# One 512-column matmul over both activation parts in the long sums, the first MLP matmul and gate/up

**Profile.** One profiled execution on the slowest core, in us unless ns is written; L12 is line 12 of the kernel. 1 busy time (PEld: TensorE's weight loads), 2 busy tenths in 40 slices (PEclk: granted clock), 3 DMA queues, 4 the chain that ended last, 5 costly groups with the idle time before them and its releaser, 6 DMA issues.

```text
span 915.1 us, 18116 instructions
## 1 busy us (share of the span) xinstructions
PE 890.6 (97%) x7456; PEld 846.8 (93%) x7456; DVE 668.2 (73%) x918; ACT 512.3 (56%) x696; POOL 79.0 (9%) x56
## 2 busy tenths in 40 slices
PE   5999999899999999999999999999998999999998
PEld 3899999788888889999999999988898999999998
DVE  6878998998699987777866555545886766666642
ACT  2466756577878674436555543446567654544431
POOL 0124000000355440000000000000000000000000
PEclk9999999999999999999999999999999999999999
DMA  9764563767322237573855655544441446555650
GB/s 377 294 233 167 189 212 120 269 225 248 121 93 93 93 117 257 203 299 110 306 185 186 215 196 185 185 158 164 139 138 48 138 150 206 198 183 188 231 204 22
DMA packets 25084, 168.00 MB, mean 184 GB/s; under 512 B 2868, under 2 KB 4532, under 8 KB 5048
## 3 DMA queue, kind: packets, MB, share of 16 engines
q1 hardware_dynamic: 23760, 164.90, 51.2%
q10 hardware_dynamic: 1256, 2.12, 0.7%
HBM read 165.95 MB, written 1.06 MB: 183 GB/s over the span
## 4 chain that ended last, share of the span: by engine, by line
PE 67%; DVE 13%; ACT 9%; DMA 5%; issue 4%; POOL 0%; SPq 0%; DVEq 0%; ACTq 0%; POOLq 0%
PE bank L1867 66%; DMA raw<-w_stream 4%; DVE wlo L1110 4%; ACT whi L573 4%; DVE acc L1155 2%; DMA adas<-w_stream 1%; DVE cvt L1344 1%; ACT kw__113 L825 1%; PE bank L2140 1%; DVE eb L1435 1%; DVE hlo L1213 1%; DVE hn L1207 0%; ACT ew L792 0%; ACT prob L724 0%; DVE sslo L1471 0%
## 5 line engine op out<-in xcount | busy, mean ns | idle before, releaser
L1867 PE MATMUL bank<-hhi,whi 128*128 128x256 f32 (+1 forms) x1364 | 381.3, 281 | 1.4 <-DVE hlo L1213 0.8
L1110 DVE TENSOR_TENSOR wlo<-raw,whi 128x2048 fp32r<-128x2048 f32 (+1 forms) x130 | 299.2, 2302 | 102.9 <-ACT whi L573 100.8
L1867 PE MATMUL bank<-hlo,whi 128*128 128x256 f32 (+1 forms) x1352 | 373.5, 277 | 0.0
L1867 PE MATMUL bank<-hhi,wlo 128*128 128x256 f32 (+1 forms) x1352 | 371.9, 277 | 0.0
L573 ACT ACTIVATE whi<-raw 128x2048 fp32r<-128x2048 f32 (+1 forms) x132 | 251.0, 1901 | 97.0 <-PE bank L1867 62.9
L1867 PEld LDWEIGHTS bank<-hhi,whi 128*128 128x128 f32 (+1 forms) x1364 | 254.8, 187 | 12.1 <-issue 10.7
L1867 PEld LDWEIGHTS bank<-hlo,whi 128*128 128x128 f32 (+1 forms) x1352 | 253.7, 188 | 0.1
L1867 PEld LDWEIGHTS bank<-hhi,wlo 128*128 128x128 f32 (+1 forms) x1352 | 252.8, 188 | 0.0
L1867 PE MATMUL bank<-fhi,whi 128*128 128x256 f32 x432 | 119.2, 276 | 0.0
L1867 PE MATMUL bank<-flo,whi 128*128 128x256 f32 x432 | 119.2, 276 | 0.0
L1867 PE MATMUL bank<-fhi,wlo 128*128 128x256 f32 x432 | 119.2, 276 | 0.0
(11 more groups left out here) (298 smaller groups left out, 1310.1 us busy)
## 6 DMA issues: line engine op xcount, KB each, us to landing
raw<-w_stream SPq DMA_DIRECT2D x147, 1024.0 KB, 4.9
adas<-w_stream SPq DMA_DIRECT2D x8, 1024.0 KB, 8.7
xres<-x_t SPq DMA_DIRECT2D x1, 1024.0 KB, 10.2
out<-oute SPq DMA_DIRECT2D x8, 128.0 KB, 3.6
tabs<-tabs_in_dram ACTq DMA_DIRECT2D x1, 641.0 KB, 8.5
tabs<-tabs_in_dram ACTq DMA_DIRECT2D x1, 512.0 KB, 4.3
hankel<-bucket_rows ACTq DMA_DIRECT2D x1, 512.0 KB, 12.2
cols<-cols_in_dram ACTq DMA_DIRECT2D x1, 325.0 KB, 8.2
```

Source lines behind the costliest of these rows:

```text
L1110: nc.vector.tensor_tensor(out=wlo[:, c % RING, 0:n], in0=raw[:, r % RING, 0:n], in1=whi[:, c % RING, 0:n].bitcast(f32), op=ALU.subtract)\
L1867: return nc.tensor.matmul(out, lhsT, rhs, start=start, stop=stop)
```

**Timings so far.**

- Time, median of 3 runs: 917.57 us (915.63 to 921.11)
- Profiled execution: its own time, its span: 916.85 us, 915.1 us
- TensorE (PE) matmul, busy: 890.6 us, 97% of the span
- TensorE weight load (PEld), busy: 846.8 us, 93%
- VectorE (DVE), busy: 668.2 us, 73%
- ScalarE (ACT), busy: 512.3 us, 56%
- Granted TensorE clock: 0.998 of full speed
- Chain of work that ended last: PE 67%, DVE 13%, ACT 9%, DMA 5%, issue 4%

**Task.**

```python
# first block
merged = g_attn * (attn @ w_attn_out) + g_ssd * (ssd @ w_ssd_out)      # w_ssd_out 2048 x 1024
x  = x + gate1 * (merged @ w_o)
h2 = rms_norm(x, norm2_w) * (1.0 + scale2) + shift2
ff = jnp.square(jax.nn.relu(h2 @ w_mlp1)) @ w_mlp2                      # 1024 x 4096, 4096 x 1024
x  = x + gate2 * ff
# second block, after its attention
u  = rms_norm_2(h, norm2_w)
h  = h + (jax.nn.silu(u @ w_gate) * (u @ w_up)) @ w_down                # 1024 x 2816 twice, 2816 x 1024
```

**Modification.** In `so`, `m1`, `m2`, `gu` and `dn`, a block's `whi` is loaded once, for one matmul whose 512 columns are the hi part and the lo part side by side; `wlo` then takes the 256 hi columns as before. The sums of the lo part stand in their own 256 columns and are added to the hi sums afterwards: by ScalarE copying one half out of PSUM and VectorE adding the other (`so`, `m1`, `gu`), or by two VectorE additions (`m2`, `dn`). For `m1` and `gu`, whose chunks make two output blocks, a chunk's sums need 1024 columns, so two double banks alternate. `turned_tables` is called no more in `m1` and `gu`. In `m1`, VectorE's `split` (which makes `wlo` two chunks ahead) comes after the addition and the squaring of the current chunk.

```diff
-        uses("m1", 16, fr_done)
+        uses("m1", 16, ff_done, 2, -1)
-        uses("gu", 22, gev_done)
+        uses("gu", 22, gev_done, 2, -1)
...
             def relu_chunk(i, turn=None):
-                nc.scalar.activation(fr[:, i % 2, :], both(USE["m1"] + i), ACT.Relu).then_inc(fr_done, 1)
-                act.wait_ge(fr_done, turned(i + 1, turn))
-                nc.scalar.activation(at_block(fhi, 2 * i, 2, turn, 2 * TURN), fr[:, i % 2, :], ACT.Square)\
+                nc.scalar.activation(two_blocks(fr[:, i % 2, :]), wide_half(USE["m1"] + i, 1), ACT.Copy)\
+                  .then_inc(fr_done, 1)
+                act.wait_ge(ff_done, turned(2 * i + 2, turn, 2 * TURN))
+                nc.scalar.activation(at_block(fhi, 2 * i, 2, turn, 2 * TURN), ff[:, i % 2, :], ACT.Copy)\
                   .then_inc(fhi_done, 1)
...
             def squared_chunk(i, turn=None):
+                dve.wait_ge(fr_done, turned(i + 1, turn))
+                nc.vector.tensor_tensor(out=two_blocks(fr[:, i % 2, :]), in0=wide_half(USE["m1"] + i, 0),
+                                        in1=two_blocks(fr[:, i % 2, :]), op=ALU.add).then_inc(ff_done, 1)
+                dve.wait_ge(ff_done, turned(2 * i + 1, turn, 2 * TURN))
+                nc.vector.scalar_tensor_tensor(out=ff[:, i % 2, :], in0=fr[:, i % 2, :], scalar=0.0,
+                                               in1=fr[:, i % 2, :], op0=ALU.max, op1=ALU.mult).then_inc(ff_done, 1)
                 split(FIRST["m1"] + i + AHEAD, turn)
-                dve.wait_ge(fr_done, turned(i + 1, turn))
-                nc.vector.tensor_tensor(out=ff[:, i % 2, :], in0=fr[:, i % 2, :], in1=fr[:, i % 2, :],
-                                        op=ALU.mult).then_inc(ff_done, 1)
...
                     dve.wait_ge(gemm_done, FIRST["m2"] + i + 1)
+                    step(block_added(USE["m2"] + b, 1, b, mod[:, 40 + b:41 + b]))
+                    after()
                     add_block(USE["m2"] + b, 0, b, mod[:, 40 + b:41 + b])
...
             def gated_chunk(i, turn=None):
-                nc.vector.tensor_tensor(out=fr[:, i % 2, :].rearrange("p (a t) -> p a t", a=2),
-                                        in0=gemm_bank[(USE["gu"] + i) % 2][:, :].rearrange("p (a t) -> p a t", a=2),
-                                        in1=spread(rb2[:, :], 1, 2), op=ALU.mult).then_inc(gev_done, 1)
+                nc.vector.tensor_tensor(out=into, in0=wide_half(USE["gu"] + i, 0), in1=into, op=ALU.add)\
+                  .then_inc(gev_done, 1)
+                dve.wait_ge(gev_done, turned(2 * i + 1, turn, 2 * TURN))
+                nc.vector.tensor_tensor(out=into, in0=into, in1=spread(rb2[:, :], 1, 2), op=ALU.mult)\
+                  .then_inc(gev_done, 1)
...
+            def parted(c, i, bank, at, hi, both, start, stop):
+                w = slice(i * P, (i + 1) * P)
+                mm(bank[:, :].rearrange("p (a t) -> p a t", a=2), whi[:, c % RING, w], both, start, False)
+                return mm(bank[:, at:at + T], wlo[:, c % RING, w], hi, False, stop)
...
+            def first_parted_pair(name, made, before):
+                c, u = FIRST[name], USE[name]
+                arrived(c)
+                bank_free(u)
+                bank_free(u + 1)
+                for kb in range(KD):
+                    pe.wait_ge(made, before + kb + 1)
+                    for m in range(2):
+                        last = parted(c, m * KD + kb, wide_bank[(u + 1) % 2][:, m * 512:(m + 1) * 512], 0,
+                                      hhi[:, kb, :], h_parts[:, :, kb, :], kb == 0, kb == KD - 1)
+                last.then_inc(gemm_done, 1)
...
             def last_sums(kb):
-                if kb in (2, 5):
-                    turned_tables()
...
             def long_sums(name, nkb, made, per):
-                        last = product(c, b, gemm_bank[u % 2][:, 0:T], fhi, flo, kb, kb == 0, kb == nkb - 1)
+                        last = parted(c, b, gemm_bank[u % 2], 0, fhi[:, kb, :], f_parts[:, :, kb, :],
+                                      kb == 0, kb == nkb - 1)
```

More of the change, by code:

```diff
@@ L115, in transformer_pair @@
     onec = place("onec", [P, 1], f32)
-    hhi = place("hhi", [P, KD, T], f32r)
-    hlo = place("hlo", [P, KD, T], f32r)
+    h_parts = place("h_parts", [P, 2, KD, T], f32r)
+    hhi, hlo = h_parts[:, 0], h_parts[:, 1]
     xres = place("xres", [P, KD, T], f32)
@@ L146, in transformer_pair @@
     xcv = place("xcv", [P, NC_, T], f32, A0 + 22 * KB)
-    sslo = place("sslo", [P, ND, T], f32r, A0 + 22 * KB)
+    ss_parts = place("ss_parts", [P, 24 + ND, T], f32r, A0 + 22 * KB)
+    sslo, sshi = ss_parts[:, 0:ND], ss_parts[:, 24:24 + ND]
     zt = place("zt", [P, ND, T], f32, A0 + 46 * KB)
-    sshi = place("sshi", [P, ND, T], f32r, A0 + 46 * KB)
     xtok = place("xtok", [P, NT, DI], f32, A0 + 62 * KB)
@@ L190, in transformer_pair @@
     mg32 = place("mg32", [P, 2, T], f32, TMP + 2 * KB)
-    fhi = place("fhi", [P, FF1 // P, T], f32r, A0)
-    flo = place("flo", [P, FF1 // P, T], f32r, A0 + 32 * KB)
+    f_parts = place("f_parts", [P, 2, FF1 // P, T], f32r, A0)
+    fhi, flo = f_parts[:, 0], f_parts[:, 1]
     fr = place("fr", [P, 2, 512], f32, A0 + 64 * KB)
@@ L240, in transformer_pair, with wide_half, two_blocks @@
     with ctx:
-        banks = [ctx.enter_context(nc.psum_tensor(f"bank{i}", [P, 512], f32)) for i in range(8)]
+        wide_bank = [ctx.enter_context(nc.psum_tensor(f"bank{2 * i}", [P, 1024], f32)) for i in range(2)]
+        banks = [wide_bank[i // 2][:, i % 2 * 512:(i % 2 + 1) * 512] for i in range(4)]
+        banks += [ctx.enter_context(nc.psum_tensor(f"bank{i}", [P, 512], f32)) for i in range(4, 8)]
         gemm_bank, side = banks[:2], banks[2:]
+        def wide_half(u, a):
+            return wide_bank[(u + 1) % 2][:, :].rearrange("p (m a t) -> p m a t", m=2, a=2)[:, :, a, :]
+        def two_blocks(ap):
+            return ap.rearrange("p (m t) -> p m t", m=2)
         def use(r):
@@ L354, in transformer_pair @@
         res_done, out_sent = sem("res_done"), sem("out_sent")
-        emptied = [(dtf_done, 1)]
+        emptied = [(dtf_done, 1, 1)]
         USE = {"dt": 0}
@@ L362, in uses @@
             USE[name] = len(emptied)
-            emptied.extend((s, of + per * (i + 1)) for i in range(n))
+            emptied.extend((s, of + per * (i + 1), per) for i in range(n))
         uses("q", 5, qsq_done)
-        emptied.append((qkv_out, 6))
+        emptied.append((qkv_out, 6, 1))
         USE["k"], USE["v"] = USE["q"] + 4, USE["q"] + 5
@@ L372, in transformer_pair @@
         uses("gs", 4, gs_out)
-        uses("so", 8, so_out)
+        uses("so", 8, so_out, 2, -1)
         uses("wo", 4, x_new, 2)
-        uses("m1", 16, fr_done)
+        uses("m1", 16, ff_done, 2, -1)
         uses("m2", 8, x_new, 1, KD)
@@ L865, in _ @@
             for i in range(8):
+                out_of(FIRST["so"] + i)
+                if i >= 2:
+                    act.wait_ge(mg_done, i - 1)
+                nc.scalar.activation(so32[:, i % 2, :], gemm_bank[(USE["so"] + i) % 2][:, T:2 * T],
+                                     ACT.Copy).then_inc(mgh_done, 1)
                 if i < 7:
@@ L1072, in _, with gated_first @@
             roots_kept(3)
+            def gated_first(i, turn=None):
+                act.wait_ge(ff_done, turned(32 + i + 1, turn))
+                nc.scalar.activation(at_block(fhi, i, 1, turn, TURN), ff[:, i % 2, T:2 * T], ACT.Copy)\
+                  .then_inc(fhi_done, 1)
             def silu_chunk(i, turn=None):
                 c = FIRST["gu"] + i
-                act.wait_ge(gev_done, turned(i + 1, turn))
+                out_of(c, turn)
+                nc.scalar.activation(two_blocks(fr[:, i % 2, :]), wide_half(USE["gu"] + i, 1), ACT.Copy)\
+                  .then_inc(fr_done, 1)
+                if i > 0:
+                    gated_first(i - 1, turn)
+                split(c + AHEAD + 1, turn)
+                act.wait_ge(gev_done, turned(2 * i + 2, turn, 2 * TURN))
                 nc.scalar.activation(ff[:, i % 2, 0:T], fr[:, i % 2, 0:T], ACT.Silu).then_inc(fr_done, 1)
[L1079 to L1082, removed]
             for i in range(PEELED):
@@ L1088, in _ @@
                     silu_chunk(i, turn)
+            gated_first(SIZE["gu"] - 1)
             for i in range(SIZE["dn"]):
@@ L1518, in _ @@
                     dve.wait_ge(mgl_done, i - 1)
+                dve.wait_ge(mgh_done, 2 * i + 1)
                 nc.vector.tensor_tensor(out=so32[:, i % 2, :], in0=gemm_bank[(USE["so"] + i) % 2][:, 0:T],
+                                        in1=so32[:, i % 2, :], op=ALU.add).then_inc(so_out, 1)
+                dve.wait_ge(so_out, 2 * i + 1)
+                nc.vector.tensor_tensor(out=so32[:, i % 2, :], in0=so32[:, i % 2, :],
                                         in1=gsd[:, i, :], op=ALU.mult).then_inc(so_out, 1)
-                dve.wait_ge(so_out, i + 1)
+                dve.wait_ge(so_out, 2 * i + 2)
```

(78 more changed lines are left out.)

**Effect.** The kernel now needs 2.1% more time.

The kernel became slower: 938.73 us (median of 10 runs, 935.33 to 945.18) against 919.28 us (10 runs, 915.63 to 925.88), a ratio of 1.0213 with a 95% interval of 1.0182 to 1.0245. The profiled execution took 935.99 us over a span of 934.2 us, 19.1 us more than before.

The account below looks back on a forecast made before the run. TensorE was taken to set the pace where the change acts. Gains of 10 and 1.4 us less waits of 2, 1 and 1 us gave 7.4 us off, about 910.5 us, between 903 and 918.

Parts of the forecast that it names:

- the sizing of the gain: In the 1168 blocks, two matmuls for three, each keeping its 6.5 ns: 340 to 333 ns, taken as 10 us off.
- The way to the other side: Two loads a block fall into the slower 120 ns step for good, waits stay: about 921 us; slower had chance 0.16.
- The waits: Late chunks in the first MLP matmul, first gate/up pair, exposed second additions: 2, 1 and 1 us against the gain.
- the fourth and fifth chunk of `m1`: At the start of the first MLP matmul, the weight rest queues behind addition and squaring: about 1 us late each.
- The first `gu` chunk: At the start of gate/up, the first pair must wait for both banks: about 1 us.
- the second addition: At the ends of `m2` and `dn`, VectorE's extra addition stands exposed: 0.5 us each.
- The four groups of transposes: Transposes dropped from `m1` and `gu` give back 0.35 us a group, 1.4 us in all.

**Why the prediction was wrong: the 512-column matmul has the slow pace.**

**The main cause.** TensorE was the limit in the changed stages, as said, and stayed it. Its 256-column matmuls run at one of two steady paces, 113.3 ns from start to start (quick) or 117.8 (slow), and the kernel before ran most of these stages at the quick one. A 512-column matmul takes 235 ns from its start to the next, where two 256-column ones take 227, and the 256-column matmul beside it takes 118 instead of 113: both have the slow pace. So a block went from 340 to 353 ns with one matmul and one weight load less. In `m2`, which is nothing but 256 such blocks, that is 87.0 us before and 90.5 after. Over 1168 blocks at 13 ns it is an estimated 15 us of the 19.1 us by which the span grew, a little less because `m1` ran at the slow pace up to its fourth chunk before the change too. With each wide matmul issued as two narrow ones, and nothing else of the change undone, `m2` went back to 87.0 us and the kernel from 938.7 to 929.5 us; with only the transposes put back it stayed at 938.3 us.

Narrow matmuls can be slow as well. With only the transposes taken out of the kernel before, ten executions took 915.7 to 932.1 us, and in the longest, the one with a trace, `m2` took 90.5 us, as long as with wide matmuls. So at the slow pace a third of the loads less is worth nothing, and what the change loses is the quick pace: the trace of the changed kernel has no stretch of it in the wide blocks, and all its executions took 935.3 us or more.

**The step that failed** was the sizing of the gain: that some 6.5 ns of each matmul are not columns, that each matmul left keeps them or hides them, and that a block therefore falls from 340 to 333 ns or less, 10 us in all. The block went to 353 ns. The 6.5 ns were taken for a price per matmul, from one width alone; 113 ns at 256 columns cannot tell a price per matmul from one per column. At 512 columns a price per matmul would give 220 ns, and the trace has 235, twice the 118 ns that 256 columns take at the slow pace. So what is not columns grew with the columns. With a third of the loads of a block gone, nothing was given back. The Trainium skill, page "TensorE: Matmul & The Clock Gate", section "Back-to-back issue gap", gives N / 2.4 + 2.5 ns as the gap of an isolated matmul at the full clock, 109 ns at 256 columns and 216 at 512; an estimate by it, for a stream that it is not meant for, is a block that goes from 328 to 325 ns. Here the trace has 113 to 118 and 235, and the measurement decides.

**The way to the other side** was named rightly in kind: the slow step of about 120 ns, seen ahead of the transposes, lasting for good, at 921 us and with a small chance. Its price was too low: it was put at the loss of the gain, a block of some 340 ns, while the slow step falls on all 768 columns and makes it 353. It was also not one chance among others but what the wide matmul does: with the transposes put back (938.3 us), with the two halves adjacent in memory (937.1 us), and with all matmuls 512 wide (1069.0 us), no stretch of wide matmuls ran at 227 ns. And the step was read as the transposes' doing, which in `gu` it was not: there the trace before has 113 ns already ahead of them, behind four other 128-column matmuls.

**The waits** were about right, and small. A delay of 1 us each was foreseen for the fourth and fifth chunk of `m1`; one of 0.97 us came at the fourth, and one of 1.2 us in `gu`, which was not foreseen, where the same chain of addition, scaling and weight rest stands behind the first chunks. The first `gu` chunk waited 1.88 us for the second bank, not 1. At the end of `dn` the second addition stands exposed, some 0.4 us. The four groups of transposes, 0.36 us each, are saved. That is about 3 us net and, beside the pace, most of what remains of the 19.1 us.

**Left open** is why the wide matmul is slow. In the form used here each matmul brings a weight load of its own (6272 of each after the change), so the width and the distance between two loads change together, and no run separates them. What sends narrow matmuls to one pace or the other is open too.

**What to carry to other kernels.**

Here the loads were hidden, and fewer of them gave nothing back; what counted was the distance between two starts, and a wider instruction has to be timed at its own width before a gain is read from the narrow one. Divide the window's time by the blocks done in it, not by its matmuls: busy share, load count and clock all looked as good or better here while a block took 13 ns more. And compare the pace of a stage that the change leaves alone, over several traces: `wo` ran at 113 ns before and at 118 after, but also at 118 with all matmuls narrow again and at 113 with all of them wide in the stage ahead of it. A difference of that size in one stage of one trace is not yet the change's.

**What the runs showed of the hardware that was not expected.**

In the stages told of here the granted clock reads 1.00, the 2.4 GHz level. There, streams of 256-column matmuls with a weight load each run at one of two steady paces, 113.3 or 117.8 ns from start to start, and as a rule keep it over hundreds of matmuls until something else is issued between them or TensorE waits. In the trace before, four transposes in a row were followed by the quick one in `m1`, and four other 128-column matmuls in `gu`. Without the transposes one execution of that kernel kept 117.8 ns over all of `m2`. The weight loads are busy for the whole of the window at either pace (87.5 us of 87.5 in `m2` before, 165.5 of 165.5 in `m1` and `m2` of that execution), so their busy share does not tell the two apart. The same instructions took one pace in one execution and the other in another: two chunks of `gs`, the stage just ahead of `so`, ran at 113.5 ns in the trace before and at 117.8 in that after, with no difference in their code.

Matmuls of 512 columns showed 235 ns in pairs with 256-column ones, and among themselves 233 ns on average, in some stretches as 231 and 236 in turns. In the changed kernel, with the transposes put back, and with the two halves adjacent, 14 to 16 single ones of the 1168 took under 230 ns, most of them just behind an interruption; no stretch of them kept twice the quick pace.
